# Gathering an expert's two vectors as one row of 8 KB, or as two rows of 4 KB from two tables

## The chip, the cores and the metric

One core of one Trainium2 chip. The time is the device time of one execution in microseconds; a kernel's figure is the median of its runs. The engines are TensorE (PE, with its weight loads as PEld), VectorE (DVE), ScalarE (ACT), GpSimd (POOL) and SyncE (SP); 16 DMA engines move data between the chip's memory and the core's SBUF. DMAs are issued here by SP and POOL, the indirect ones by POOL alone.

## What is computed

Two blocks of a model in float32, for 512 tokens of width 1024. All of the first block and most of the second (projections, convolutions, three attentions) lie before the part that matters here, the last layer, which picks 128 of 16384 experts for each token (8 heads with 16 each) and adds them up, weighted (`chunk` takes 128 tokens at a time):

```python
def peer(hn, w_q, sub_keys, u_emb, v_emb):
    q = (hn @ w_q).reshape(B, T, PEER_HEADS, 2, PEER_HALF)
    s = jnp.einsum('bthpd,hpkd->bthpk', q, sub_keys).astype(jnp.float32)
    ...
    best, pos = lax.top_k(cand.reshape(B, T, PEER_HEADS, n_cand), PEER_TOPK)
    experts = jnp.take_along_axis(cand_idx.reshape(B, T, PEER_HEADS, n_cand), pos, axis=-1)
    gates = jax.nn.softmax(best, axis=-1).astype(hn.dtype)
    ...
    def chunk(args):
        xc, ec, gc = args
        u = u_emb[ec]
        a = jax.nn.gelu(jnp.einsum('nd,nkd->nk', xc, u))
        return jnp.einsum('nk,nkd->nd', gc * a, v_emb[ec])
```

So each token needs, for each of its 128 experts, a vector u (1024 numbers, 4 KB) for a dot product, and a vector v (4 KB) that is scaled and summed. That is 512 x 128 x 8 KB = 537 MB of gathered rows.

## The kernel before

The host lays u and v of an expert side by side, so that the table `peer_uv` has rows of 8 KB. The 512 tokens are four tiles of 128, one token to a partition. The work is 32 items (`ITEMS`; a tile and a head), each with 16 experts to a token: 512 steps (`N_ROWS`), which the program calls rows. One step moves one row of the table to each of the 128 partitions, 1 MB in all.

There are 14 buffers (`ROW`, 8 KB to a partition; `ROW_PLACE` gives a step its buffer), of which steps 0 to 69 use seven, those up to 204 nine, and the others all, as earlier parts of the kernel give up their space. Each engine runs its own list of steps, in program order:

- POOL (line 2596) issues one indirect DMA for each step, with the expert numbers of the step (`IDX`) as row offsets. Ahead of it, it waits until the buffer's last user is done (`row_used`, line 2583) and, every 16 steps, for the expert numbers of the next item (`idx_ready`).
- DVE, `dots` (lines 2408 to 2416): waits for the row's landing (`row_full`, one semaphore for each buffer), multiplies its first half with the token's vector and sums (line 2413, one instruction on 128x1024 elements, with a short one that reads the sum). It does two steps in a row (a batch), then a piece of the choice of experts two items ahead (lines 2354 to 2398), then `weigh` (line 2422), the product of gate and gelu, which waits for ACT.
- ACT: `activate` (line 1705), the gelu of the two sums; `scale_rows` (line 1713), which waits for `weigh` and multiplies the second half of each of the two rows by its weight, in place.
- PE, `weighted_rows` (line 1285): eight transposing matmuls against the identity, which add the scaled half to the tile's sum in PSUM. The last one counts up `row_used`, which gives the buffer back to POOL. Between them PE works out the queries and key scores of later items (line 1253).
- SP loads the weights of those queries (2 MB each), and stores the results.

POOL issues plain loads too, earlier in the kernel (line 2479): among them `w_kv_up`, with 1024 numbers (4 KB) to a partition, and `cmp_w1`, with 4096 (16 KB). The last store, by SP at line 597, is a 128x1024 tile, 4 KB to a partition.

Of the kernel before, what the change touches and what calls it, by code (L numbers as in the profile page):

```python
# [17 lines left out]
D, L, LC, P = 1024, 512, 256, 128  # L18
# [51 lines left out]
ROW_KB = [48, 56, 64, 72, 80, 16 * FREE_SLOT, 16 * FREE_SLOT + 8, 40, 160, 176, 184, 32, 96, 16 * QUERY_SLOT]  # L70
# [19 lines left out]
def row_place(i):  # L90

    if i < 70:
        return i % 7
    if i < 205:
        return (7, 8, 0, 1, 2, 3, 4, 5, 6)[(i - 70) % 9]
    return (9, 10, 11, 12, 13, 7, 8, 0, 1, 2, 3, 4, 5, 6)[(i - 205) % 14]


ROW_PLACE = [row_place(i) for i in range(N_ROWS)]
ROW_BEFORE = [max([k for k in range(i) if ROW_PLACE[k] == ROW_PLACE[i]], default=None) for i in range(N_ROWS)]  # L100
ROW_USE = [ROW_PLACE[:i + 1].count(ROW_PLACE[i]) for i in range(N_ROWS)]
# [28 lines left out]
def build(nc, a, out):  # L130
# [8 lines left out]
    with ctx:  # L139
        def sem(name):  # L140
            return ctx.enter_context(nc.semaphore(name))
# [11 lines left out]
        def area(kb, *shape, dt=None):  # L153

            n = int(np.prod(shape))
            v = arena[:, int(kb * KB):int(kb * KB) + n]
            if dt is not None:
                v = v.bitcast(dt)
            if len(shape) == 2:
                v = v.rearrange("p (a b) -> p a b", b=shape[1])  # L160
            elif len(shape) == 3:
                v = v.rearrange("p (a b c) -> p a b c", b=shape[1], c=shape[2])
            elif len(shape) == 4:
                v = v.rearrange("p (a b c d) -> p a b c d", b=shape[1], c=shape[2], d=shape[3])
            return v

        vcol, at = {}, 0
# [136 lines left out]
        IDX = NEWTON[:, N_ROWS:2 * N_ROWS].bitcast(i32).rearrange("p (n k) -> p n k", k=16)  # L304

        ROW = [area(kb, 2 * D) for kb in ROW_KB]
# [66 lines left out]
            gelu_done wgt_ready row_scaled x_turned y_out tok_ready fin_sq fin_sqrt fin_ready  # L373
            out_stored pq_full pq_used mem_o_used xb_ready chunks_summed last_sum last_sq last_root last_gain sgu_biased ug_biased row_used p_exp cmp_shifted mask_loaded""".split()
        S = {n: sem(n) for n in names}
        row_full = [sem(f"row_full{i}") for i in range(len(ROW_KB))]

        def bank(j, n=512, lo=0, p0=0, p1=P):
            return psum[p0:p1, j[0] * 512 + lo:j[0] * 512 + lo + n]
# [9 lines left out]
        def full(eng, j):  # L389

            eng.wait_ge(bank_full[j[0]], j[1])
# [152 lines left out]
        first_block, at = {}, 0  # L544
# [840 lines left out]
        def _(act):  # L1385
# [29 lines left out]
            for s, (lo, n) in enumerate(SEGS):  # L1415
                for c in range(4):
                    at = POOL_W * c + POOL_AT[s]
# [289 lines left out]
            def scale_rows(b):  # L1707

                act.wait_ge(S["wgt_ready"], b + 1)
                for i in BATCHES[b]:  # L1710
                    n, e = divmod(i, 16)
                    v_row = ROW[ROW_PLACE[i]][:, D:2 * D]
                    fn(v_row, v_row, ACT.Copy, scale=GATES[:, n, e:e + 1]).then_inc(S["row_scaled"], 1)  # L1713

            def token_part(t, q):
# [72 lines left out]
            for n in range(ITEMS):  # L1788
                for q, b in enumerate(ITEM_BATCHES[n]):
                    if (n, q) == (20, 0):  # L1790
                        for t in range(2):
                            square(t)
                        roots(0, 2)
                    activate(b)
                    if n + 2 < ITEMS and q == 5:
                        topk_exp(n + 2)
                    scale_rows(b)
                    if n - 1 in TILE_LAST and q == 0:
                        y_out(ITEM_TILE[n - 1])
                    if n - 1 in TILE_LAST and q == 1:  # L1800
                        token_out(ITEM_TILE[n - 1])
                    if n % 2 == 1 and n // 2 + 2 < HEADS2:
                        if q == 1:
                            query_out(n // 2 + 2)
                        if q == 4:
                            scores_out(n // 2 + 2)
                    if (n, q) == (31, 2):
                        square(2)
                        roots(2, 3)
                    second_half(b)  # L1810
# [18 lines left out]
        def _(dve):  # L1829
# [62 lines left out]
            for t in range(6):  # L1892
                for h in range(4):
                    i = 4 * t + h
# [9 lines left out]
            for i in range(8):  # L1904
                g, s = divmod(i, 2)
                lo, n = SEGS[s]
# [13 lines left out]
            for i in range(8):  # L1920
                h, s = divmod(i, 2)
                lo, n = SEGS[s]
# [485 lines left out]
            def dots(b):  # L2408

                for i in BATCHES[b]:  # L2410
                    dve.wait_ge(row_full[ROW_PLACE[i]], 16 * ROW_USE[i])
                    u = ROW[ROW_PLACE[i]][:, 0:D]
                    v.tensor_tensor_reduce(out=u, in0=u, in1=HNT[ITEM_TILE[i // 16]][:, :], scale=1.0, scalar=0.0,  # L2413
                                           op0=ALU.mult, op1=ALU.add, accum_out=DOTS[:, i:i + 1]).then_inc(S["u_dotted"], 1)
# [24 lines left out]
            for n in range(ITEMS):  # L2439
                for q, b in enumerate(ITEM_BATCHES[n]):  # L2440
                    if (n, q) == (16, 0):
                        read_out(dve, j_th[1])
                    dots(b)
                    if n + 2 < ITEMS and q in (1, 3):
                        best_keys(n + 2, q // 2)
                    if n + 2 < ITEMS and q == 5:
                        best_pairs(n + 2)
                    if n + 2 < ITEMS and q == 7:
                        experts(n + 2)
                    weigh(b)  # L2450
                    if (n, q) == (20, 3):
                        dve.wait_ge(S["fin_loaded"], 16)
                        finish(0, 0, 2)
                    if (n, q) == (31, 4):
                        finish(1, 2, 3)
                    second_half(b)
# [18 lines left out]
        def _(pool):  # L2475
            g = nc.gpsimd
# [34 lines left out]
            for w_i in range(4):  # L2511
# [3 lines left out]
                n = POOL_W - 8 + w  # L2515
# [5 lines left out]
                for s, (lo, m) in enumerate(SEGS):  # L2521
                    at = POOL_AT[s] - 8
# [4 lines left out]
                at = POOL_W * w_i + 8  # L2527
# [50 lines left out]
            for i in range(N_ROWS):  # L2578
                n, e = divmod(i, 16)
                if e == 0:  # L2580
                    pool.wait_ge(S["idx_ready"], n + 1)
                if ROW_BEFORE[i] is not None:
                    pool.wait_ge(S["row_used"], ROW_BEFORE[i] + 1)
                else:
                    kb = ROW_KB[ROW_PLACE[i]]
                    if kb in (40, 160):
                        full(pool, j_o3[1][3])
                    elif kb == 80 or kb in (16 * FREE_SLOT, 16 * FREE_SLOT + 8):
                        pool.wait_ge(S["w_used"], N_RING - 2)
                    elif kb in (176, 184) or kb == 16 * QUERY_SLOT:  # L2590
                        pool.wait_ge(S["mem_o_used"], 2)
                    elif kb == 32:
                        pool.wait_ge(S["h_ready"], 56)
                    elif kb == 96:
                        full(pool, j_sc[7])
                g.indirect_dma_start(out=ROW[ROW_PLACE[i]][:, :], out_offset=None, in_=a["peer_uv"],  # L2596
                                     in_offset=bass.IndirectOffsetOnAxis(ap=IDX[:, n, e:e + 1], axis=0))\
                 .then_inc(row_full[ROW_PLACE[i]], 16)


def chunks(w):
# [140 lines left out]
```

## Time and profile before

| | |
|---|---|
| time, median of 3 runs | 2570.69 us (2568.36 to 2574.4) |
| the profiled execution's own time | 2567.75 us |
| its span, first to last instruction | 2565.9 us |
| busy in it: PE, DVE, ACT, POOL | 2023.4, 1426.7, 1067.8, 632.9 us |
| moved by DMA | 653.36 MB, of which 547.13 by POOL's queue |

The profile's busy shares are means over the whole span. The gathering takes its last half, from the first indirect transfer at 1221 us on. In the rows further down, a stretch is given with each engine's busy time, the granted clock of TensorE, the mean busy share of the 16 DMA engines and what they moved. The share is a sum of the packets' times, so it can come out a little over 1. In a timeline, the bracket behind an instruction gives the idle time of its engine just before it and what ended that; "issue" there means that the profile shows nothing that the engine waited for.

### The profile page before, as it was taken

Reading aid. Unit: us, or ns where it says so; the run is one execution under the profiler, and the core shown is the slowest. Engines: PE = TensorE matmul, PEld = TensorE weight load, DVE = VectorE, ACT = ScalarE, POOL = GpSimd, SP = SyncE. Lnnn points to the kernel's source line nnn. Section 1 sums busy time; section 2 is a strip of 40 time slices with the busy share of each in tenths; the row PEclk is TensorE's granted clock in tenths of the full one; section 3 lists DMA queues with packets and bytes.
Section 4 is the critical chain, followed back from the end, with each engine's and each line's share of the span. In section 5 each row is a group of like instructions: output and inputs, shape, how many; then the busy total and the mean of one; then the engine's idle time right before and its main releaser. Section 6 shows DMA issues by size and latency. Waiting matters only on the chain.

```text
span 2565.9 us, 26524 instructions
## 1 busy us (share of the span) xinstructions
PE 2023.4 (79%) x9700; PEld 1425.4 (56%) x9700; DVE 1426.7 (56%) x3727; ACT 1067.8 (42%) x1644; POOL 632.9 (25%) x603
## 2 busy tenths in 40 slices
PE   7999999999999998999766676666666666566565
PEld 3555644546444654478666565655555555555554
DVE  0111340256344785223777777787767677677765
ACT  2100031245121255122475565565555565455555
POOL 0502000010000000000343443444434344344341
PEclk9999999999999898999898888878877878788777
DMA  8103342000112100030999999999999999999996
GB/s 325 66 33 131 132 175 77 33 1 1 73 66 103 66 34 33 33 148 34 380 414 407 419 422 421 421 421 421 421 422 421 422 421 421 422 422 421 421 421 263
DMA packets 86466, 653.36 MB, mean 255 GB/s; under 512 B 9410, under 2 KB 12770, under 8 KB 14146
## 3 DMA queue, kind: packets, MB, share of 16 engines
q0 software_dynamic: 75584, 547.13, 51.5%
q1 hardware_dynamic: 10754, 104.55, 10.3%
q8 instruction: 77, 1.26, 0.2%
q14 instruction: 51, 0.42, 0.0%
HBM read 649.55 MB, written 2.10 MB: 254 GB/s over the span
## 4 chain that ended last, share of the span: by engine, by line
PE 49%; DMA 32%; DVE 11%; ACT 4%; issue 2%; POOL 2%; SPq 0%; DVEq 0%; POOLq 0%; ACTq 0%; PEldq 0%
DMA arena<-in_peer_uv,newton 31%; PE psum L619 20%; PE psum L1285 4%; DVE arena L2413 3%; ACT arena L1713 2%; PE psum L1160 2%; PE psum L714 2%; POOL arena L2596 2%; PE psum L737 2%; PE psum L899 1%; PE psum L1225 1%; PE psum L810 1%; PE psum L1096 1%; DVE arena L2391 1%; DVE small L2392 1%
## 5 line engine op out<-in xcount | busy, mean ns | idle before, releaser
L1285 PE MATMUL psum<-ident,arena 128*128 128x128 f32 x4096 | 676.8, 333 | 466.9 <-ACT arena L1713 465.7
L1285 PEld LDWEIGHTS psum<-ident,arena 128*128 128x128 f32 x4096 | 601.1, 174 | 555.0 <-ACT arena L1713 540.7
L2596 POOL DMA_INDIRECT arena<-in_peer_uv,newton x512 | 557.4, 1089 | 838.0 <-PE psum L1285 682.2
L2413 DVE CUSTOM_DVE_ANT_0 arena<-arena 128x1024 f32<-128x1024 f32 x512 | 620.1, 1223 | 244.6 <-DMA arena<-in_peer_uv,newton 241.7
L1713 ACT ACTIVATE arena<-arena,newton 128x1024 f32<-128x1024 f32 x512 | 560.8, 1142 | 263.1 <-DVE newton L2422 263.1
L619 PE MATMUL psum<-arena 128*128 128x512 f32 (+3 forms) x1376 | 521.7, 540 | 5.7 <-PE psum L619 2.1
L1390 ACT ACTIVATE arena<-psum 128x512 f32<-128x512 f32 (+9 forms) x295 | 154.9, 541 | 626.1 <-PE psum L619 274.1
L619 PEld LDWEIGHTS psum<-arena 128*128 128x128 f32 (+1 forms) x1376 | 258.6, 189 | 263.3 <-issue 251.7
L1705 ACT ACTIVATE arena<-arena 128x2 f32<-128x2 f32 (+1 forms) x258 | 52.5, 203 | 273.4 <-DVE arena L2413 269.6
L1253 PE MATMUL psum<-arena 128*128 128x256 f32 x480 | 138.6, 419 | 4.1 <-DMA arena<-in_weights 3.6
L1253 PEld LDWEIGHTS psum<-arena 128*128 128x128 f32 x480 | 94.2, 217 | 14.2 <-DMA arena<-in_weights 4.0
L2422 DVE TENSOR_TENSOR newton<-newton,arena 128x2 f32<-128x2 f32 (+1 forms) x258 | 41.8, 162 | 89.9 <-ACT arena L1705 85.8
L2160 DVE SCALAR_TENSOR_TENSOR arena<-arena,vec 128x512 f32<-128x512 f32 x120 | 80.9, 742 | 0.0
L2479 POOL DMA_DIRECT2D arena<-in_sub_keys x1 | 0.5, 534 | 321.7 <-PE psum L1160 321.7
L1225 PE MATMUL psum<-arena 128*128 128x256 f32 x256 | 66.0, 404 | 0.3 <-PE psum L1225 0.3
L1437 ACT ACTIVATE arena<-arena 128x512 f32<-128x512 f32 (+1 forms) x28 | 14.5, 568 | 115.3 <-DVE arena L1961 115.3
L1160 PE MATMUL psum<-arena 128*128 128x256 f32 x256 | 57.0, 379 | 1.1 <-ACT arena L1390 1.1
L1225 PEld LDWEIGHTS psum<-arena 128*128 128x128 f32 x256 | 50.5, 208 | 7.1 <-issue 1.0
L1160 PEld LDWEIGHTS psum<-arena 128*128 128x128 f32 x256 | 48.4, 190 | 8.4 <-issue 1.9
L2076 DVE TENSOR_REDUCE small<-psum 128x1 f32<-128x768 f32 x32 | 30.6, 958 | 40.3 <-PE psum L900 39.2
L1705 ACT ACT_TABLE_LOAD x37 | 47.5, 1283 | 0.7
L714 PE MATMUL psum<-arena 128*128 128x256 f32 (+1 forms) x128 | 44.0, 505 | 4.4 <-DMA arena<-in_weights 4.0
(349 smaller groups left out, 2081.2 us busy)
## 6 DMA issues: line engine op xcount, KB each, us to landing
arena<-in_weights SPq DMA_DIRECT2D x47, 2048.0 KB, 8.8
arena<-in_peer_uv,newton POOLq DMA_INDIRECT x512, 25.1
arena<-in_xin SPq DMA_DIRECT2D x2, 1536.0 KB, 18.4
arena<-in_fnet_w POOLq DMA_DIRECT2D x1, 2048.0 KB, 15.8
arena<-in_cmp_w POOLq DMA_DIRECT2D x1, 2048.0 KB, 7.6
out<-arena SPq DMA_DIRECT2D x4, 512.0 KB, 21.8
arena<-in_mem POOLq DMA_DIRECT2D x1, 1024.0 KB, 6.2
arena<-in_sub_keys POOLq DMA_DIRECT2D x1, 1024.0 KB, 7.1
```

Of the source, the lines that this page charges most:

```text
L619: ins = mm(bank(j, n, p1=m), w[:, k, 0:m], src[:, k, lo:lo + n], start=(k == 0), stop=(k == kc - 1))
L714: ins = mm(bank(j, m), w[:, c, k, :], H[:, k, lo:lo + m], start=(k == 0), stop=(k == KC - 1))
L1160: ins = mm(bank(j, HL), w[:, c % 4, k, :], HM[:, s, k, :], start=(k == 0), stop=(k == KC - 1))
L1225: ins = mm(bank(j, HL), w[:, c % 4, k, :], MO[:, s, k, :], start=(k == 0), stop=(k == KC - 1))
L1253: ins = mm(bank(j, HL, HL * p), PQW[:, 2 * (hp % 2) + p, k, :], (HA, HB)[s][:, k, :], start=(k == 0), stop=(k == KC - 1))
L1285: ins = mm(bank(j_y[t][q], P, m * P), ROW[ROW_PLACE[i]][:, lo:lo + P], ident[:, :], start=(first and m == 0), stop=last, is_transpose=True ...
L1390: ins = fn(dst, bank(j, n, lo, p0, p1), func)
L1705: fn(x, x, ACT.Gelu_apprx_tanh).then_inc(S["gelu_done"], 1)
L1713: fn(v_row, v_row, ACT.Copy, scale=GATES[:, n, e:e + 1]).then_inc(S["row_scaled"], 1)
L2160: ins = v.scalar_tensor_tensor(out=CACC[:, c, :], in0=src, scalar=w, in1=CACC[:, c, :], op0=ALU.mult, op1=ALU.add)
L2413: v.tensor_tensor_reduce(out=u, in0=u, in1=HNT[ITEM_TILE[i // 16]][:, :], scale=1.0, scalar=0.0, op0=ALU.mult, op1=ALU.add, accum_out=DOTS ...
L2596: g.indirect_dma_start(out=ROW[ROW_PLACE[i]][:, :], out_offset=None, in_=a["peer_uv"], in_offset=bass.IndirectOffsetOnAxis(ap=IDX[:, n, e: ...
```

## The change

The host no longer lays the tables side by side. Each step's indirect DMA becomes two, one for u from `peer_u` into the first half of the buffer, one for v from `peer_v` into the second, each with 4 KB to a partition and with a semaphore of its own for each buffer. The dot product waits for the first alone; ACT waits for the second ahead of each scaling. Buffers, their order and the release by PE stay as they are. Each row still needs both halves before PE can add it.

```diff
-        row_full = [sem(f"row_full{i}") for i in range(len(ROW_KB))]
+        u_full = [sem(f"u_full{i}") for i in range(len(ROW_KB))]
+        v_full = [sem(f"v_full{i}") for i in range(len(ROW_KB))]
...
                     v_row = ROW[ROW_PLACE[i]][:, D:2 * D]
+                    act.wait_ge(v_full[ROW_PLACE[i]], 16 * ROW_USE[i])
                     fn(v_row, v_row, ACT.Copy, scale=GATES[:, n, e:e + 1]).then_inc(S["row_scaled"], 1)
...
-                    dve.wait_ge(row_full[ROW_PLACE[i]], 16 * ROW_USE[i])
+                    dve.wait_ge(u_full[ROW_PLACE[i]], 16 * ROW_USE[i])
...
-                g.indirect_dma_start(out=ROW[ROW_PLACE[i]][:, :], out_offset=None, in_=a["peer_uv"],
-                                     in_offset=bass.IndirectOffsetOnAxis(ap=IDX[:, n, e:e + 1], axis=0))\
-                 .then_inc(row_full[ROW_PLACE[i]], 16)
+                at = bass.IndirectOffsetOnAxis(ap=IDX[:, n, e:e + 1], axis=0)
+                g.indirect_dma_start(out=ROW[ROW_PLACE[i]][:, 0:D], out_offset=None, in_=a["peer_u"], in_offset=at)\
+                 .then_inc(u_full[ROW_PLACE[i]], 16)
+                g.indirect_dma_start(out=ROW[ROW_PLACE[i]][:, D:2 * D], out_offset=None, in_=a["peer_v"], in_offset=at)\
+                 .then_inc(v_full[ROW_PLACE[i]], 16)
...
-        "peer_uv": np.concatenate([i["peer_u_2"][0], i["peer_v_2"][0]], axis=1),
+        "peer_u": i["peer_u_2"][0],
+        "peer_v": i["peer_v_2"][0],
```

On POOL, where the first buffers run out and POOL begins to wait for their release, the program before reads (a row for each run of like instructions; `newton` is the tile that holds the expert numbers):

```order
L2596 DMA arena<-in_peer_uv,newton 128x2048 x3
L2596 DMA arena<-in_peer_uv,newton 128x2048 [waits w_used] x3
L2596 DMA arena<-in_peer_uv,newton 128x2048 [waits row_used] x9
L2596 DMA arena<-in_peer_uv,newton 128x2048 [waits row_used,idx_ready]
L2596 DMA arena<-in_peer_uv,newton 128x2048 [waits row_used] x15
```

and the changed program, at the seventh and eighth step (after the second issue of the sixth):

```order
L2601 DMA arena<-in_peer_v,newton 128x1024
L2599 DMA arena<-in_peer_u,newton 128x1024 [waits w_used]
L2601 DMA arena<-in_peer_v,newton 128x1024
L2599 DMA arena<-in_peer_u,newton 128x1024 [waits row_used]
L2601 DMA arena<-in_peer_v,newton 128x1024
```

Each step has two issues in place of one; the waits stand ahead of the first alone.

On ACT, near the end of the gathering (gelu at line 1705 and scaling at 1713 before), two batches of two steps read before

```order
L1705 ACTIVATE arena<-arena 128x2 [waits u_dotted]
L1713 ACTIVATE arena<-arena,newton 128x1024 [waits wgt_ready]
L1713 ACTIVATE arena<-arena,newton 128x1024
L1705 ACTIVATE arena<-arena 128x2 [waits u_dotted]
L1713 ACTIVATE arena<-arena,newton 128x1024 [waits wgt_ready]
```

and now (lines 1706 and 1715)

```order
L1706 ACTIVATE arena<-arena 128x2 [waits u_dotted]
L1715 ACTIVATE arena<-arena,newton 128x1024 [waits v_full10,wgt_ready]
L1715 ACTIVATE arena<-arena,newton 128x1024 [waits v_full11]
L1706 ACTIVATE arena<-arena 128x2 [waits u_dotted]
L1715 ACTIVATE arena<-arena,newton 128x1024 [waits v_full12,wgt_ready]
```

The order is the same; each scaling has a wait for the landing of its second half.

## Rows read from the trace of the kernel before

**Rows 1.** The page: the span, the busiest engine, the chain by engine.
```profile
span 2565.9 us, 26524 instructions
...
PE 2023.4 (79%) x9700; PEld 1425.4 (56%) x9700; DVE 1426.7 (56%) x3727; ACT 1067.8 (42%) x1644; POOL 632.9 (25%) x603
...
PE 49%; DMA 32%; DVE 11%; ACT 4%; issue 2%; POOL 2%; SPq 0%; DVEq 0%; POOLq 0%; ACTq 0%; PEldq 0%
```
**Rows 2.** Stretches of the gathering, its start and a later one, all engines.
```profile
core 0: us, PE busy (x) PEld busy (x) DVE busy (x) ACT busy (x) POOL busy (x), PEclk, DMA share, GB/s
1221.00:1400.00 179.00, 124.22 (x718) 108.36 (x717) 132.03 (x378) 106.68 (x150) 70.93 (x67) 0.87 0.99 405
...
2200.00:2400.00 200.00, 120.34 (x693) 107.99 (x693) 146.00 (x395) 109.29 (x141) 81.80 (x76) 0.80 1.01 421
```
**Rows 3.** Line 2596 alone: durations, idle time before it, landing.
```profile
L2596 POOL DMA_INDIRECT arena<-in_peer_uv,newton x512: 939/945/1991, 1221.3 to 2523.1; - x171
...
  PE psum L1285: 682.2, 305
...
  issue: 62.5, 204
...
DMA to landing us min/median/max: 5.6/25.1/34.9
```
**Rows 4.** Timeline of POOL, the first issues: start, duration, idle before.
```profile
1222.65 0.97 POOL L2596 DMA_INDIRECT arena<-in_peer_uv,newton  x1 [0.30 <-issue]
...
1228.96 1.13 POOL L2596 DMA_INDIRECT arena<-in_peer_uv,newton  x1 [0.30 <-issue]
1239.65 0.94 POOL L2596 DMA_INDIRECT arena<-in_peer_uv,newton  x1 [9.56 <-PE psum L1285]
```
**Rows 5.** Costliest groups on the page: busy us, mean ns, idle before.
```profile
L2596 POOL DMA_INDIRECT arena<-in_peer_uv,newton x512 | 557.4, 1089 | 838.0 <-PE psum L1285 682.2
L2413 DVE CUSTOM_DVE_ANT_0 arena<-arena 128x1024 f32<-128x1024 f32 x512 | 620.1, 1223 | 244.6 <-DMA arena<-in_peer_uv,newton 241.7
```
**Rows 6.** Timeline of DVE and POOL near the last issues.
```profile
2517.60 1.23 DVE L2413 CUSTOM_DVE_ANT_0 arena<-arena 128x1024 f32<-128x1024 f32 x1 [1.25 <-DMA arena<-in_peer_uv,newton]
2517.77 1.87 POOL L2596 DMA_INDIRECT arena<-in_peer_uv,newton  x1 [3.10 <-PE psum L1285]
...
2519.94 0.94 POOL L2596 DMA_INDIRECT arena<-in_peer_uv,newton  x1 [0.30 <-issue]
2520.09 1.23 DVE L2413 CUSTOM_DVE_ANT_0 arena<-arena 128x1024 f32<-128x1024 f32 x1 [0.82 <-DMA arena<-in_peer_uv,newton]
...
2522.57 1.23 DVE L2413 CUSTOM_DVE_ANT_0 arena<-arena 128x1024 f32<-128x1024 f32 x1 [1.25 <-DMA arena<-in_peer_uv,newton]
2523.11 1.50 POOL L2596 DMA_INDIRECT arena<-in_peer_uv,newton  x1 [0.30 <-issue]
```
**Rows 7.** Timeline of DVE around 2057 us, its dot products alone.
```profile
2055.57 1.22 DVE L2413 CUSTOM_DVE_ANT_0 arena<-arena 128x1024 f32<-128x1024 f32 x1
...
2056.72 1.22 DVE L2413 CUSTOM_DVE_ANT_0 arena<-arena 128x1024 f32<-128x1024 f32 x1
...
2059.51 1.22 DVE L2413 CUSTOM_DVE_ANT_0 arena<-arena 128x1024 f32<-128x1024 f32 x1
```
**Rows 8.** Timeline of POOL, two plain loads (w_kv_up and cmp_w1).
```profile
54.38 0.53 POOL L2479 DMA_DIRECT2D arena<-in_w_kv_up  x1
...
656.87 0.53 POOL L2479 DMA_DIRECT2D arena<-in_cmp_w  x1
```
**Rows 9.** Stretches: the last store; loads, mostly 16 KB to a partition.
```profile
2564.00:2565.00 1.00, 0.00 (x0) 0.00 (x0) 0.00 (x0) 0.00 (x0) 0.00 (x0) 0.50 0.98 401
362.00:380.00 18.00, 16.65 (x101) 8.63 (x100) 13.02 (x23) 11.54 (x19) 0.53 (x1) 1.00 1.00 425
```
**Rows 10.** Timeline of the end: the last dot product, the last scaling.
```profile
2552.72 1.23 DVE L2413 CUSTOM_DVE_ANT_0 arena<-arena 128x1024 f32<-128x1024 f32 x1 [1.00 <-DMA arena<-in_peer_uv,newton]
...
2554.42 1.15 ACT L1713 ACTIVATE arena<-arena,newton 128x1024 f32<-128x1024 f32 x1 [0.23 <-DVE newton L2422]
```

## The prediction

> **What bounds the kernel now.** I read first the page's shares, then the stretches, then the one group that carries the second half. The page gives PE, the busiest engine, 79% of the span, and its chain of waits lies half in PE and a third in transfers [rows 1]; that average mixes two halves. From 1221 us on, the stretches show the 16 DMA engines at a share of 0.99 to 1.01, with 421 GB/s once the start is over, while in the later stretch PE is 60% busy, DVE 73%, ACT 55% and POOL 41% [rows 2]. One row moves 128 x 8 KB = 1.049 MB, at 421 GB/s 2.49 us; 512 rows at that pace are 1275 us, and the issues indeed run from 1221.3 to 2523.1 us [rows 3]. So the row transfers set the pace of the last half; POOL waits 682 us for PE to give row buffers back [rows 3], and a transfer lands 25.1 us after its issue at the median, behind a queue of others. POOL's waiting is slack as long as the DMA engines are the slower ones.
>
> **What one issue costs POOL.** An indirect transfer holds POOL for 945 ns at the median [rows 3]. Issued without a break, the next starts 0.30 us after the last ended (62.5 us over 204 cases, 0.306 each [rows 3]; the second issue shows it behind the first, with no wait between them in the program [rows 4]). That is 0.945 + 0.306 = 1.251 us. But the mean is 1089 ns and the longest 1991 [rows 3, 5]. The timeline near the end tells why: the issue that starts at 2517.77, while a dot product of DVE (2517.60, 1.23 us) runs, ends at 2519.64, 0.81 us after the dot; the one at 2523.11 inside the dot of 2522.57 ends 0.81 us after that dot; the one at 2519.94 that starts just ahead of a dot takes 0.94 [rows 6]. So the issue needs something, early in its run, that a running dot holds; it then waits for the dot's end. The dot itself is not longer for it: 1.23 us in each case, 1223 ns in the mean [rows 5, 6]. The wait is at most 1991 - 945 = 1046 ns, and 1089 - 945 = 144 ns in the mean. All told an issue costs POOL 1.089 + 0.306 = 1.395 us.
>
> **The change part by part.**
> *Twice the issues.* 512 indirect transfers become 1024, and nothing between the two of a row is a wait. That the duration doesn't go with the bytes I take from the direct transfers, where a load with 4 KB to a partition and one with 16 KB take POOL 0.53 us alike [rows 8]; it is the weakest step here, as no indirect transfer of another size is in the trace. A row then costs POOL at least 2 x 1.251 = 2.50 us and, at the mean, 2 x 1.395 = 2.79 us. The transfers of a row take 2.49 us now. POOL's slack (2.49 - 1.40 = 1.1 us a row) is spent whole, and POOL is late by 0.3 us a row. This is the term that decides.
>
> *Which end of 1.251 to 1.395 and beyond.* A dot runs 1.23 us in every row of some 2.5 to 2.8 us, so two moments of POOL have to fall into the rest. If dots came evenly, 1.25 us between the two moments would just fit, and POOL would settle in the gaps. They don't come evenly: the ones at 2055.57 and 2056.72 are back to back, the next comes 2.8 us later [rows 7], since DVE does them in pairs with the choice of later experts between. If moments and dots were independent, the wait would be 0.52 us (half of 1.046) in 1.046 / T of the cases: T = 2.50 + 2 x 1.046 x 0.52 / T, T = 2.88 us. The 144 ns that 512 issues show lie between; I take them, because they are measured against this very mix of pairs and gaps.
>
> *The DMA engines.* 4 KB instead of 8 KB a packet. The last store, with rows of 4 KB, moves 401 GB/s at a share of 0.98, 409 at a full share; the gathers of 8 KB 421 at 1.01, so 417; loads that are mostly of 16 KB 425 at 1.00 [rows 2, 9]. 4 KB is 2% dearer (1 to 3% by the rounding; a store, not a gather, is the nearest row): 2.49 x 1.02 = 2.54 us a row. That is below POOL's 2.79 and so hidden behind it; it would cost 512 x 0.05 = 26 us if POOL kept up.
>
> *Dots wait for the first half alone.* The shortest landing of a row is 5.6 us [rows 3], of which 2.49 is the transfer; half a row lands in about 5.6 - 1.25 = 4.35 us (an estimate). With a queue that POOL can't keep full, the landing falls from 25 us to about that. It takes no time off the pace, which is POOL's.
>
> *The wait added on ACT.* Scaling waits for the second half; behind it on ACT stand the next pair's gelu, and PE's transposes and so the buffer wait for it. The second half is issued 1.4 us after the first. ACT scales 1.70 us after the dot's start at the end of the kernel (2552.72 to 2554.42 [rows 10]), so the second half is there by then. I cost it at nothing; without that cover it is up to 1.4 us a pair, but not on the pace while POOL is late.
>
> *The start.* POOL's first seven issues take till 1230.1 (1228.96 + 1.13) and it then stands idle till 1239.65 [rows 4]; fourteen at 1.25 us end at 1238.8. Nothing is lost there.
>
> *The sum, on the profiled run.* First issue 1221.3 [rows 3], 1024 x 1.395 = 1428.5, so the last pair starts at 2649.8 - 2.8 = 2647.0. Its first half lands at 2651.3 and its dot starts. From the last dot to the end the kernel takes 2565.9 - 2552.7 = 13.2 us [rows 1, 10]: 2664.5 us, 98.6 more than the span of 2565.9. That run took 2567.75 by its own time, the median of the runs is 2570.69; I add the difference to the median: **2669 us**, 3.8% slower.
>
> **A rule that speaks against this.** Here an issue takes POOL 1.25 us at least [rows 3, 4], as long as the half row that it moves (2.49 / 2 = 1.25). The Trainium skill, "DMA: Bandwidth & Descriptors", section "Issuing engines are not separate DMA queues", calls the time to initiate a DMA "usually small relative to the DMA itself". By that rule POOL would not bind and the time would be that of the first rival below; this trace does not bear it out for indirect transfers of this size.
>
> **The rivals.**
> 1. *POOL falls into step with the dots* and loses nothing, 2.50 us a row, so the transfers at 2.54 set the pace. For it: the two moments just fit between evenly spaced dots, and a POOL that was held by one dot starts from that dot's end. Against it: the uneven pairs [rows 7]. Price 13 to 38 us, 26 at 2%: 2597 us (2584 to 2609).
> 2. *POOL is held more often*, since issues without a break meet every dot, where before half of them were placed by PE: 2.88 us a row, 46 us over the forecast: 2715 us, and some more with the other two-input products of DVE.
> 3. *Faster.* If 4 KB cost no more per byte and POOL kept up, halves that land earlier would free the seven buffers of the start earlier: the first 179 us run at 405 instead of 421 GB/s [rows 2], worth 179 x (1 - 405 / 421) = 6.8 us: 2564 us. It decides from a POOL price of 2.49 us a row downwards, under the 2.50 that the trace shows without any hold.
> 4. *The change doesn't do what it says*: if the halves landed together, dots would gain nothing. The pace is POOL's in that case too, and the time the forecast's within the 1.25 us of one half.
>
> **How the numbers follow.** POOL binds at about the mean price: 0.60 (rival 4 is within it). Rival 1: 0.20. Rival 2: 0.12. Rival 3: 0.04, and 0.04 that it comes out level. 0.2% (5 us) is about what a measurement of this kernel can tell from no change. The range reaches down to rival 1's cheap end, 2584, and up over rival 2 with 14 us for the other products, 2730; about 0.12 is left outside. Faster 0.04, same 0.04, slower 0.92.
>
> **What would show it.** Right: POOL's 1024 indirect transfers at a mean near 1.09 us, over 75% busy in the stretches from 1400 to 2600; its idle time put down to "issue", the wait for PE's transposes down from 682 us to under 100; DMA share near 0.9 at some 380 GB/s; the landing down from 25 us to 5 to 10; DVE waiting for the first table's transfers. Wrong: a DMA share still at 1.0 with a landing over 20 us (rival 1), a mean issue over 1.15 us (rival 2), or issues far under 945 ns, which would make rows shorter than I hold possible and undo the main term.

## The result

The changed kernel takes 2690.8 us (median of 4 runs, 2680.42 to 2699.53), the kernel before 2571.3 beside it: 1.0457 times the time, 95% interval 1.0438 to 1.0476. It is 4.6% slower; 3.8% and 2669 us were forecast. The profiled execution took 2687.66 us with a span of 2685.8, 119.9 over the span of before.

The page of the changed kernel (the engines' shares; the two gather queues' groups with busy us, mean ns of one, idle before; the dot products' group):

```profile
span 2685.8 us, 27294 instructions
...
PE 2068.3 (77%) x9700; PEld 1461.7 (54%) x9700; DVE 1433.7 (53%) x3727; ACT 1068.2 (40%) x1644; POOL 1199.2 (45%) x1115
...
PE 46%; POOL 21%; DMA 12%; DVE 9%; issue 8%; ACT 4%; SPq 0%; DVEq 0%; POOLq 0%; PEldq 0%; ACTq 0%
...
L2415 DVE CUSTOM_DVE_ANT_0 arena<-arena 128x1024 f32<-128x1024 f32 x512 | 623.5, 1225 | 359.5 <-DMA arena<-in_peer_u,newton 358.1
...
L2599 POOL DMA_INDIRECT arena<-in_peer_u,newton x512 | 544.6, 1064 | 254.3 <-issue 136.0
L2601 POOL DMA_INDIRECT arena<-in_peer_v,newton x512 | 579.0, 1131 | 156.1 <-issue 155.5
...
arena<-in_peer_u,newton POOLq DMA_INDIRECT x512, 6.3
arena<-in_peer_v,newton POOLq DMA_INDIRECT x512, 6.4
```

The chain of waits now holds 21% POOL, 8% "issue" and 12% DMA, where before it held 2% of each of the first two and 32% DMA [rows 1]. POOL has 1024 issues of 1064 and 1131 ns, 1097 in the mean, against 1089 [rows 5]. A first half lands 6.3 us after its issue at the median (4.2 at the least), where a row took 25.1 [rows 3]: hardly a queue is left ahead of it. What POOL waits for (total us, times, longest), and two stretches of the gathering:

```profile
POOL arena L2601 <- issue: 155.5, 510, 0.3
POOL arena L2599 <- issue: 136.0, 446, 0.3
...
POOL arena L2599 <- PE psum L1286: 25.9, 64, 2.5
```

```profile
core 0: us, PE busy (x) PEld busy (x) DVE busy (x) ACT busy (x) POOL busy (x), PEclk, DMA share, GB/s
1221.00:1400.00 179.00, 123.65 (x680) 107.49 (x679) 127.22 (x367) 97.08 (x140) 132.95 (x122) 0.85 0.96 367
...
2200.00:2400.00 200.00, 117.55 (x649) 105.24 (x647) 132.48 (x357) 100.99 (x130) 157.56 (x140) 0.77 1.00 383
```

The 682 us for which POOL waited for buffers [rows 3] have become 26 (the row with "PE psum L1286"). POOL is busy 79% of the later stretch (157.56 of 200) where it had 41% [rows 2], and nearly all its other time is the 0.30 us between two issues. PE, DVE and ACT are less busy than before in the same stretch. The transfers run at 383 instead of 421 GB/s.

The timeline of POOL and DVE, some 12 us of it (start, duration, idle before):

```profile
2003.73 1.22 DVE L2415 CUSTOM_DVE_ANT_0 arena<-arena 128x1024 f32<-128x1024 f32 x1 [1.31 <-DMA arena<-in_peer_u,newton]
2004.78 0.99 POOL L2599 DMA_INDIRECT arena<-in_peer_u,newton  x1 [0.30 <-issue]
2006.08 0.95 POOL L2601 DMA_INDIRECT arena<-in_peer_v,newton  x1 [0.30 <-issue]
2006.98 1.22 DVE L2415 CUSTOM_DVE_ANT_0 arena<-arena 128x1024 f32<-128x1024 f32 x1
...
2007.33 1.70 POOL L2599 DMA_INDIRECT arena<-in_peer_u,newton  x1 [0.30 <-issue]
...
2008.79 1.23 DVE L2415 CUSTOM_DVE_ANT_0 arena<-arena 128x1024 f32<-128x1024 f32 x1 [0.58 <-DMA arena<-in_peer_u,newton]
2009.33 1.50 POOL L2601 DMA_INDIRECT arena<-in_peer_v,newton  x1 [0.30 <-issue]
```

The issue at 2007.33 begins inside the dot that ends at 2008.20 and ends 0.83 us after it (2009.03); the next begins inside the dot that ends at 2010.02 and ends at 2010.83, again 0.81 after. The one at 2006.08, which begins with no dot running, takes 0.95. That is the pattern of [rows 6], now in a chain without a break. And DVE itself waits: 358 us for the first halves (242 for whole rows before [rows 5]).

### The profile page after: what moved, and what is told of

Its sections match the earlier page's. It is cut to its first block, busy times and chain, and to the rows that moved or that the text cites. A ratio compares the mean times of both kernels' runs of the same rounds, so it can differ in the third digit from the quotient of the medians.

```text
span 2685.8 us, 27294 instructions
## 1 busy us (share of the span) xinstructions
PE 2068.3 (77%) x9700; PEld 1461.7 (54%) x9700; DVE 1433.7 (53%) x3727; ACT 1068.2 (40%) x1644; POOL 1199.2 (45%) x1115
## 4 chain that ended last, share of the span: by engine, by line
PE 46%; POOL 21%; DMA 12%; DVE 9%; issue 8%; ACT 4%; SPq 0%; DVEq 0%; POOLq 0%; PEldq 0%; ACTq 0%
PE psum L620 19%; DMA arena<-in_peer_u,newton 12%; POOL arena L2601 11%; POOL arena L2599 10%; PE psum L1286 5%; DVE arena L2415 3%; ACT arena L1715 2%; PE psum L1161 2%; PE psum L715 2%; PE psum L738 2%; PE psum L900 1%; PE psum L1226 1%; PE psum L811 1%; PE psum L1097 1%; PE psum L908 1%
## 5 line engine op out<-in xcount | busy, mean ns | idle before, releaser
L1286 PE MATMUL psum<-ident,arena 128*128 128x128 f32 x4096 | 704.8, 342 | 545.3 <-ACT arena L1715 543.9
L1286 PEld LDWEIGHTS psum<-ident,arena 128*128 128x128 f32 x4096 | 626.6, 180 | 636.0 <-ACT arena L1715 618.9
L2415 DVE CUSTOM_DVE_ANT_0 arena<-arena 128x1024 f32<-128x1024 f32 x512 | 623.5, 1225 | 359.5 <-DMA arena<-in_peer_u,newton 358.1
L2599 POOL DMA_INDIRECT arena<-in_peer_u,newton x512 | 544.6, 1064 | 254.3 <-issue 136.0
L2601 POOL DMA_INDIRECT arena<-in_peer_v,newton x512 | 579.0, 1131 | 156.1 <-issue 155.5
L1254 PE MATMUL psum<-arena 128*128 128x256 f32 x480 | 146.1, 437 | 2.1 <-DMA arena<-in_weights 1.7
L1254 PEld LDWEIGHTS psum<-arena 128*128 128x128 f32 x480 | 99.3, 229 | 13.6 <-DMA arena<-in_weights 2.1
L2555 POOL COPY arena<-arena 32x768 f32<-32x768 f32 x8 | 7.1, 935 | 144.0 <-DVE arena L2064 144.0
L1226 PE MATMUL psum<-arena 128*128 128x256 f32 x256 | 66.8, 408 | 0.3 <-PE psum L1226 0.3
L2536 POOL TENSOR_TENSOR arena<-arena 128x768 f32<-128x768 f32 x4 | 7.2, 1811 | 125.8 <-ACT arena L1391 125.8
L1161 PE MATMUL psum<-arena 128*128 128x256 f32 x256 | 57.0, 379 | 1.1 <-ACT arena L1391 1.1
L1226 PEld LDWEIGHTS psum<-arena 128*128 128x128 f32 x256 | 51.0, 210 | 7.0 <-issue 1.0
```

The lines of the kernel that those rows point to most:

```text
L1161: ins = mm(bank(j, HL), w[:, c % 4, k, :], HM[:, s, k, :], start=(k == 0), stop=(k == KC - 1))
L1226: ins = mm(bank(j, HL), w[:, c % 4, k, :], MO[:, s, k, :], start=(k == 0), stop=(k == KC - 1))
L1254: ins = mm(bank(j, HL, HL * p), PQW[:, 2 * (hp % 2) + p, k, :], (HA, HB)[s][:, k, :], start=(k == 0), stop=(k == KC - 1))
L1286: ins = mm(bank(j_y[t][q], P, m * P), ROW[ROW_PLACE[i]][:, lo:lo + P], ident[:, :], start=(first and m == 0), stop=last, is_transpose=True ...
L2599: g.indirect_dma_start(out=ROW[ROW_PLACE[i]][:, 0:D], out_offset=None, in_=a["peer_u"], in_offset=at)\
L2601: g.indirect_dma_start(out=ROW[ROW_PLACE[i]][:, D:2 * D], out_offset=None, in_=a["peer_v"], in_offset=at)\
```

## The experiments

The theory to be tested: POOL sets the pace; an issue costs it 1.25 us whatever it moves, and more when it meets a running dot. The rivals: packets of 4 KB are what is slow; the waits in two parts do it; the holds have another cause. The code cuts show the main lines of each edit; "..." stands for lines left out.

| kernel | median us | before beside it | ratio, 95% |
|---|---|---|---|
| e_uneven: two issues, 7.75 and 0.25 KB | 2692.09 | 2573.61 | 1.0455 (1.0438 to 1.0473) |
| e_join: two issues, dots wait for both | 2693.3 | 2573.61 | 1.0468 (1.0451 to 1.0486) |
| e_sum_after: changed kernel, one-input sum for the dot | 2602.91 | 2573.61 | 1.0117 (1.0100 to 1.0133) |
| e_sum_before: kernel before, one-input sum for the dot | 2569.35 | 2573.61 | 0.9984 (0.9975 to 0.9994) |
| e_every2: every second row split | 2592.49 | 2571.44 | 1.0084 (1.0070 to 1.0098) |
| e_3of4: three of four rows split | 2605.66 | 2572.74 | 1.0130 (1.0115 to 1.0146) |
| e_tail: the last four rows split | 2571.54 | 2572.74 | 0.9995 (0.9986 to 1.0004) |

### Two issues, but no packets of 4 KB

Against the kernel before; the dots wait for both transfers:

```diff
+        "peer_u": np.concatenate([i["peer_u_2"][0], i["peer_v_2"][0][:, 0:960]], axis=1),
+        "peer_v": i["peer_v_2"][0][:, 960:D],
...
+                g.indirect_dma_start(out=ROW[ROW_PLACE[i]][:, 0:D + 960], out_offset=None, in_=a["peer_u"], in_offset=at)\
+                 .then_inc(u_full[ROW_PLACE[i]], 16)
+                g.indirect_dma_start(out=ROW[ROW_PLACE[i]][:, D + 960:2 * D], out_offset=None, in_=a["peer_v"], in_offset=at)\
+                 .then_inc(u_full[ROW_PLACE[i]], 16)
```

> Each row still takes two indirect transfers, but of 7.75 KB and 0.25 KB (the tables are cut after 1984 of the 2048 numbers; dots wait for both, ACT's own wait is gone). So POOL's work is that of the changed kernel and the packets are nearly those of the kernel before. Theory (POOL's issues set the pace): 2690 us as the changed kernel, within 15; 1024 issues at a mean near 1.10 us and at least 0.94 us each whatever they move, about 2.8 us a row; since the packets then ask for 2.5 us of every 2.8, the DMA share falls under 0.93. Rival (packets of 4 KB set the pace, since the changed kernel shows a DMA share of 1.00 at 385 GB/s): the time falls back to between 2571 and 2600 us at 420 GB/s.

2692.09 us: the changed kernel's time, without its packets. The two issue lines alone (duration min/median/max), of the 7.75 KB and then of the 0.25 KB transfers, and a stretch (columns as in the table of stretches above):

```profile
L2597 POOL DMA_INDIRECT arena<-in_peer_u,newton x512: 943/953/1992, 1223.1 to 2671.0; - x171
...
L2599 POOL DMA_INDIRECT arena<-in_peer_v,newton x512: 952/959/2024, 1224.5 to 2672.2; - x171
```

```profile
2200.00:2400.00 200.00, 118.92 (x648) 105.81 (x648) 131.48 (x357) 98.12 (x127) 156.85 (x142) 0.76 1.00 386
```

An issue takes POOL 953 ns at the median for 7.75 KB and 959 for 0.25 KB: the price is by the issue, not by the byte. This settles the step that the forecast called its weakest. One expectation missed: the DMA share did not fall under 0.93, it is 1.00 at 386 GB/s, though 421 GB/s are possible with nearly these packets. So this share, a sum of packet times, does not show by itself that the DMA engines are the bound. The run with one-input sums below says the same with the very packets of the changed kernel: there the share is 1.03 at 410 GB/s, in the changed kernel 1.00 at 383, which is 4% more packet time to the byte in the run with the short queue. The rate and the landing time tell which engine is the bound.

### Two issues, one wait

Against the changed kernel:

```diff
-                    act.wait_ge(v_full[ROW_PLACE[i]], 16 * ROW_USE[i])
...
-                    dve.wait_ge(u_full[ROW_PLACE[i]], 16 * ROW_USE[i])
+                    dve.wait_ge(u_full[ROW_PLACE[i]], 32 * ROW_USE[i])
...
-                 .then_inc(v_full[ROW_PLACE[i]], 16)
+                 .then_inc(u_full[ROW_PLACE[i]], 16)
```

> The changed kernel with one part undone: both transfers of a row count up one semaphore, and the dot product waits for both; ACT has no wait of its own. Theory: the split wait is worth nothing, 2690 us within 8; DVE waits longer by the 1.4 us between the two issues, the pace of POOL stays at 2.82 us a row. Rival (the early dots are a gain that the second issue outweighs, or the wait on ACT a loss): 15 us or more above, or below, the changed kernel.

2693.3 us (2685.01 to 2696.52), beside 2690.8 (2680.42 to 2699.53): no difference that can be told. That the dots wait for the first half alone, which is the point of the change, is worth nothing here, and ACT's added wait costs nothing that can be told; in the changed kernel ACT waited for a second half once in the whole run, for 1.0 us.

### The dot without its second input

```diff
-                    v.tensor_tensor_reduce(out=u, in0=u, in1=HNT[ITEM_TILE[i // 16]][:, :], scale=1.0, scalar=0.0,
-                                           op0=ALU.mult, op1=ALU.add, accum_out=DOTS[:, i:i + 1]).then_inc(S["u_dotted"], 1)
+                    v.reduce_sum(DOTS[:, i:i + 1], u, axis=AX).then_inc(S["u_dotted"], 1)
```

In the changed kernel:

> The changed kernel with the dot product left out: DVE only sums the first half (one input in place of two, 1024 elements as before), so what is computed is another function. Theory (the running two-input dot holds POOL's issue): the mean issue falls from 1.10 to 0.95 us, a row to 2.50 us of POOL, and the transfers (2.54 us by the forecast's 2%) set the pace: 2585 to 2615 us. Rival (the hold has nothing to do with the second input, or the packets of 4 KB set the pace anyway): the mean issue stays at 1.10 us, or the time stays above 2660 us.

and in the kernel before, as the control:

> Control: the kernel before with the same dot product left out (DVE sums one input). Theory: the issues shorten from 1.089 to 0.95 us in the mean here too, and it is worth nothing, since POOL has slack: 2571 us within 6, at 421 GB/s. Rival (DVE's work or POOL's holds are part of the pace of the kernel before): 10 us or more faster.

2602.91 us: 88 of the 119.5 us that the change costs are gone with the dot product. The groups of DVE's sum and of POOL's issues, and a stretch:

```profile
L2415 DVE TENSOR_REDUCE arena<-arena 128x1 f32<-128x1024 f32 x512 | 616.0, 1215 | 279.5 <-DMA arena<-in_peer_u,newton 278.6
...
L2598 POOL DMA_INDIRECT arena<-in_peer_u,newton x512 | 486.9, 951 | 301.0 <-issue 125.8 <-DVE newton L2397 92.1 <-PE psum L1286 83.1
L2600 POOL DMA_INDIRECT arena<-in_peer_v,newton x512 | 486.3, 950 | 156.5 <-issue 155.0 <-PE psum L1286 1.5
```

```profile
2200.00:2400.00 200.00, 123.66 (x708) 109.07 (x708) 139.66 (x301) 106.26 (x135) 141.51 (x149) 0.80 1.03 410
```

DVE's instruction is as long as before (1215 against 1225 ns), yet the issues fall to 951 and 950 ns: it is not that DVE is busy. The edit takes away two things, the second input and the writing of the 1024 products back into the buffer. Issues that begin inside shorter instructions of DVE in the same run help to tell them apart (the choice of experts; each issue stands below the instruction in which it begins):

```profile
1227.84 0.41 DVE L2358 MATCH_REPLACE8 arena<-small,arena 128x256 f32<-128x256 f32 x1
1227.99 0.94 POOL L2598 DMA_INDIRECT arena<-in_peer_u,newton  x1 [0.31 <-issue]
...
1317.21 0.42 DVE L2393 TENSOR_TENSOR arena<-arena,small 128x256 f32<-128x256 f32 x1
1317.28 1.17 POOL L2598 DMA_INDIRECT arena<-in_peer_u,newton  x1 [0.30 <-PE psum L1286]
...
1792.05 0.28 DVE L2373 COPY arena<-arena 128x256 f32<-128x256 f32 x1
1792.09 1.06 POOL L2598 DMA_INDIRECT arena<-in_peer_u,newton  x1 [0.30 <-issue]
```

The replacement writes as much as it reads and does not hold its issue (0.94 us). The product of two inputs does, until 0.82 us after its own end. So it is not the writing; the second input fits. It is not the whole rule, though: the copy, with one input, holds its issue too, also until 0.82 us after its end, and no run here shows what the copy and the product have in common.

With 0.951 + 0.305 = 1.256 us an issue, a row costs POOL 2.51 us, the transfers are the slower again at 410 GB/s, and landing goes back to 21.8 us:

```profile
arena<-in_peer_u,newton POOLq DMA_INDIRECT x512, 21.8
arena<-in_peer_v,newton POOLq DMA_INDIRECT x512, 21.8
```

In the kernel before, the same edit shortens the issues as much (951 ns) and moves the time by 0.16% only: there POOL's holds lie in its slack.

The Trainium skill ("SBUF — State Buffer", section "SBUF: two separate sides") says that VectorE and GpSimd share a pair of ports under an exclusive lock, which a VectorE instruction with two SBUF inputs takes against a GpSimd instruction that reads SBUF. The rows agree for the dot, the product and the one-input sum; the copy that holds its issue is a case that this sentence does not cover. The page has the lock work both ways, for the whole instruction. Of the other way the changed kernel's trace shows little: the dots are 1225 ns in the mean, 1223 before with half as many issues, but a dot that begins together with an issue takes 0.05 us more, and that issue is not held:

```profile
2017.39 1.28 DVE L2415 CUSTOM_DVE_ANT_0 arena<-arena 128x1024 f32<-128x1024 f32 x1
2017.42 0.95 POOL L2601 DMA_INDIRECT arena<-in_peer_v,newton  x1 [0.30 <-issue]
```

### The price of the packets

Against the changed kernel; the dots wait for all of a row:

```diff
+SPLIT = [i % 2 == 0 for i in range(N_ROWS)]
+ROW_SUM = [sum(32 if SPLIT[j] else 16 for j in range(i + 1) if ROW_PLACE[j] == ROW_PLACE[i]) for i in range(N_ROWS)]
...
+                if not SPLIT[i]:
+                    g.indirect_dma_start(out=ROW[ROW_PLACE[i]][:, :], out_offset=None, in_=a["peer_uv"], in_offset=at)\
+                     .then_inc(u_full[ROW_PLACE[i]], 16)
+                    continue
```

> Every second row is split into two transfers of 4 KB, the others stay one of 8 KB; dots wait for all of a row. POOL then needs 1.5 x 1.40 = 2.1 us a row, less than the transfers' 2.49, so that the price of packets of 4 KB shows by itself. Theory (4 KB is 2% dearer per byte): 256 rows at 0.05 us more, +13 us: 2584 us (2577 to 2591), landing still over 20 us. Rival (a row of 4 KB packets costs 1.049 MB at 385 GB/s = 2.72 us, as the share of 1.00 in the changed kernel would have it): +60 us, 2630 us.

2592.49 us, 21 more than before where 13 were expected, and 1.5 us above the expected range: the packets are dearer than the forecast's 2%. POOL has slack (110 and 196 us of waiting for PE), so this is the transfers' price. A stretch of it:

```profile
2200.00:2400.00 200.00, 122.56 (x700) 109.84 (x700) 141.56 (x385) 106.61 (x137) 123.67 (x115) 0.80 1.02 416
```

With 416 GB/s for half of the rows split, 410 for all (the one-input kernel above) and 421 for none, a row of 4 KB packets is 421 / 410 = 1.027 times as dear, 2.56 instead of 2.49 us. The 385 GB/s of the changed kernel are not the packets'.

Then a case where both prices nearly meet, three of four rows split (`i % 4 > 0`):

> Three of four rows split, every fourth left as one transfer of 8 KB; dots wait for all of a row. POOL's price a row by the measured mean: 1.75 x 1.40 = 2.45 us. The transfers, with 4 KB 2.9% dearer as the runs with one half split and with no hold show: 2.49 + 0.75 x 0.073 = 2.54 us. Theory (the larger of two means sets the pace): the transfers, just, at 412 GB/s with a landing still over 15 us: +28 us, 2599 us (2592 to 2606). Rival (POOL's holds come in bursts that seven to fourteen buffers don't level out, so that both prices add up in part): over 2612 us, with POOL's waits for PE near nothing and a landing under 12 us.

2605.66 us, at the upper end of what was expected. Landing is 21.2 us at the median for the second halves, so the transfers bind, but not from the start:

```profile
1221.00:1400.00 179.00, 125.05 (x700) 109.00 (x699) 127.92 (x365) 99.19 (x142) 117.47 (x110) 0.86 0.98 382
1400.00:1600.00 200.00, 136.41 (x770) 118.42 (x769) 145.14 (x398) 107.88 (x142) 146.44 (x135) 0.82 1.01 405
1600.00:1800.00 200.00, 132.75 (x779) 116.83 (x777) 152.38 (x416) 114.62 (x150) 153.26 (x137) 0.85 1.02 412
```

The first 379 us move 382 and 405 GB/s, the rest 412; every2 had 400 and 414 in the same two stretches. POOL seems to be late there, while seven and nine buffers are in use; no run here separates the two.

### What the early dot can give at best

Against the kernel before, whose last four rows go through DVE and ACT one by one, not in pairs as the others do:

```diff
+            for i in range(N_ROWS - 4, N_ROWS):
+                n, e = divmod(i, 16)
+                at = bass.IndirectOffsetOnAxis(ap=IDX[:, n, e:e + 1], axis=0)
+                g.indirect_dma_start(out=ROW[ROW_PLACE[i]][:, D:2 * D], out_offset=None, in_=a["peer_v"], in_offset=at)\
+                 .then_inc(v_last[i - N_ROWS + 4], 16)
```

> The kernel before, with the last four rows alone split, the four first halves issued ahead of the four second halves. POOL has slack there and the split is small, so neither the price of an issue nor that of 4 KB packets counts. Theory: all a split can give is at the end, where the last scaling (1.70 us after the last dot's start in the kernel before) need not wait for a dot any more: 1 to 3 us off, 2569 us, less than can be told from no change; the last second half lands when the last row did. Rival: early dots are worth more than that (over 5 us faster), or the four waits on ACT cost (over 3 us slower).

2571.54 us, nothing that can be told from before. The timeline of the end does not show the expected 1 to 3 us either (before, the last scaling began at 2554.42 [rows 10]); below it, the four second halves, with the time from issue to landing:

```profile
2547.78 1.22 DVE L2416 CUSTOM_DVE_ANT_0 arena<-arena 128x1024 f32<-128x1024 f32 x1
2550.47 1.15 ACT L1716 ACTIVATE arena<-arena,newton 128x1024 f32<-128x1024 f32 x1 [2.80 <-DMA arena<-in_peer_v,newton]
...
2551.82 1.22 DVE L2416 CUSTOM_DVE_ANT_0 arena<-arena 128x1024 f32<-128x1024 f32 x1
...
2555.09 1.15 ACT L1716 ACTIVATE arena<-arena,newton 128x1024 f32<-128x1024 f32 x1 [0.23 <-DVE newton L2425]
```

```profile
L2609 POOL DMA_INDIRECT arena<-in_peer_v,newton x4: 941/942/943, 2527.5 to 2531.2; - x4
...
DMA to landing us min/median/max: 22.9/23.2/23.5
```

The first halves are there early, but ACT stands 2.80 us before a scaling that waits for its second half, the next gelu is queued behind it on ACT, DVE's product of gate and gelu waits for that gelu, and the next dot stands behind that product on DVE. It begins at 2551.82, with no wait of DVE for its data ahead of it, and the last scaling starts 0.67 us later than before. But that order is not what bounds the end: the last second half, issued at 2531.2, lands 23.5 us later, at 2554.7. Before, the whole of the last row had landed when its dot began at 2552.72 [rows 10]. It was expected that the last half would land when the last row did; it landed 2.0 us later. Of this, 0.9 us may be this run's later start (first issue at 1222.2 instead of 1221.3); the rest is open. Another order of the work could have saved at most the 0.4 us between that landing and the last scaling.

No variant beats the kernel before, and the runs don't point to one: where POOL keeps up, the transfers are the bound, and packets of 8 KB are the cheapest of those measured.

## Why the prediction was right, and where it was short

**The bound and the term that decides** held: transfers before, POOL after, with twice the issues at the price of one. Forecast 1.395 us an issue, from 1.089 + 0.306; measured 1.097 + 0.305. The run with 0.25 KB shows that it is the number of issues that counts.

**Which end**: the choice of the mean hold over the two bounds (none, or moments independent of the dots) was right to 8 ns: 1097 against 1089 ns, where independence would have put a pair at 2.88 and no hold at 2.50 us; from the first issue to the last the pairs came every (2665.9 - 1226.2) / 511 = 2.82 us. That the dot is what holds POOL, which the forecast had only read off three issues, is shown by the runs with one-input sums. That the mean came out so near is in part luck: the first halves take 1064 ns in the mean and the second halves 1131 (1046 and 1147 with every second row split), and no run shows why the two should balance at the mean of the kernel before.

**What was short**, 21 us of 120, on the profiled run:

- The first issue, 1221.3 forecast, 1226.2 measured: 4.9 us. It lies in the part that no change touches; among the runs here it falls between 1221.3 and 1226.4, and the latest is the kernel before with one-input sums. What moves it is open.
- The chain of issues, 1428.5 us forecast, 1441.8 measured (1123.6 busy, 291.5 between, 26.8 of waiting for buffers). The holds are 8.5 us of the 13.3 (1123.6 - 1024 x 1.089); most of the rest is the waiting for buffers, which the forecast set at nothing and which stands in the place of some gaps.
- From the last first half to the end, 17.5 us forecast, 19.9 measured. The landing was estimated at 4.35 us, the shortest possible; the last half's dot begins 6.7 us after its issue.

**The packets of 4 KB** were sized at 2% (1 to 3); 2.7% is measured. Hidden behind POOL, as forecast.

**The early dots and ACT's wait** at nothing: shown by the run with one wait. It is also the case of the fourth rival, with both halves awaited together, and takes the forecast's pace, as that rival said.

**The first rival** (POOL falls into step, 2597 us) did not come, but its time is close to what the changed kernel takes once the holds are gone (2602.91): the price of transfers as the bound was right, and the condition, no loss to the dots, is not met. The second, 2.88 us a row, was not reached: 2.82. The third needs a pair under 2.49 us and 4 KB at no extra price; neither is so.

**The rule** of the Trainium skill ("DMA: Bandwidth & Descriptors", section "Issuing engines are not separate DMA queues") that initiating is small beside the DMA does not hold in either kernel for these transfers: some 0.95 us an issue for 0.25 KB as for 8 KB to a partition, against the 2.49 us that a row's whole transfer takes.

**What was to show it**: mean issue, POOL's share, waits for PE and landing came as listed. The DMA share "near 0.9" did not: it stayed at 1.00, and the runs without 4 KB packets and with one-input sums show that this view doesn't tell. By rate the engines were at 383 of the 410 GB/s that these packets reach, or 0.93.

## What to carry to other kernels

Before a transfer is split, price the issuing engine by the issue: count x (duration + gap) against the time in which the whole is moved; POOL's slack here was 1.1 us a row and the second issue cost 1.4. Whether a wait is worth shortening is told by what sets the pace, not by the length of the wait: DVE waited 358 us for first halves, and to let its dots start on them was worth nothing, since the pace was that of POOL's issues. And a wait that is cut in two gains nothing where the work still has to stand until the second part has landed.

## What was not expected of the hardware

- An indirect issue for 128 rows takes 939 to 959 ns (from the least to the highest median), for 256 B, 4 KB, 7.75 KB or 8 KB a row, and 0.30 us lie between two in a series.
- The DMA share of the profile stands at 1.00 at 386 GB/s, with POOL as the bound, and at 1.01 at 421; it is no proof of a full queue. With the same packets it was 1.00 at 383 GB/s and 1.03 at 410.
- One-input sums of the same length (1215 ns) don't hold POOL's issues (at most 1217 ns, 951 in the mean); its two-input dots do (up to 2027 ns). A product of two inputs and a copy with one, each of 256 numbers, hold them as well; a replacement that reads and writes 256 does not. An issue that is held ends 0.81 to 0.83 us after the instruction that held it.
- A dot that begins 0.03 us before an issue takes 1.28 us instead of 1.23, and the issue goes through.
